# One hybrid encoder layer on one core: values of all heads at once, outputs kept turned, x turned by VectorE

## The chip, the core and the metric

The kernel runs on one core of a Trainium2 chip. TensorE (PE) multiplies, VectorE (DVE), ScalarE (ACT) and GpSimd (POOL) work element by element, each from a program of its own, and SyncE (SP) issues most of the DMA transfers. Engines wait for each other on semaphores; a wait stops everything that stands behind it on its engine. The metric is the time of one execution in microseconds (us), lower is better.

## What is computed

One encoder layer over 1024 tokens of width 1024, all in fp32. One projection feeds two branches: a bidirectional state space model (SSM, 32 groups of 16 channels, 64 complex states), and an attention of 8 heads whose queries come from a latent of 256 and whose keys and values come from a latent of 128 columns (MLA). After both come the output product, a layer norm, 64 experts of which each token takes 6, a shared expert and a second layer norm.

```python
proj = x @ w_in                                    # 1024 x (512 + 256 + 160)
s = gelu(s5_bidirectional(u, ...)); s = s * sigmoid(s @ w_glu + b_glu)
q = (rms_norm(c_q) @ w_uq)                         # 8 heads x (64 + 32 rotary)
kv = (rms_norm(c_kv) @ w_ukv)                      # 8 heads x (64 key + 64 value)
p = softmax((q_nope @ k_nope.T + q_rope @ k_rope.T) * 96 ** -0.5)
a = p @ v                                          # 1024 x (8 * 64)
x1 = layer_norm(alpha * x + concat([s, a]) @ w_o)
out = layer_norm(alpha * x1 + moe(x1))             # top 6 of 64 experts, one shared
```

## The kernel before

The engines' programs are written out by hand, so the order of instructions on each engine is the order of the code. There are four stages, one after the other.

**Project** (0 to 131.46 us, line 241). SP loads x in 8 tiles of 128 rows by 1024 columns, one transfer each (line 305), and the projection's columns of the weight behind the first tile. PE turns each tile in 8 blocks of 128x128 (`turn_x`, line 335) by multiplying with the identity in its transpose mode, one tile ahead of the products that use it; DVE and ACT copy a half of each turned tile out of PSUM into `xT`. Then come the products for the latents (line 368) and for the SSM inputs.

**Attend and scan** (131.46 to 509.7 us, line 575). Eight heads follow each other, and with each head four groups of the SSM. A head runs over 8 steps t, one tile of 128 queries each. In step t PE makes the scores of tile t + 2 (`scores`, L723), turns the probabilities of tile t in 8 blocks (L845), does a piece of SSM work or a part of the next head's preparation (`between`), and in odd steps multiplies values with the turned probabilities of the last two tiles (L855). ACT makes the exponentials (`exponent`, L897) and keeps their row sums in `total`; it copies the turned probabilities out of PSUM (L936). DVE takes the row maximum two tiles ahead (`top`, L983). The scores stand unnormalised; what the division by the row sum needs is done late: ACT copies the output pair to `oh` (`keep_pair`), PE turns it back to rows of queries (`turn_pair`, L777), and DVE multiplies it by the reciprocal of the sums into `k.o` (`finish`, L985). Beside this DVE runs the scans of the SSM (L1014) and ACT copies the SSM's convolution kernel out of PSUM (L911, L912), from which SP sends DMAs.

The next head's preparation has four parts, ("q", "q", "k", "v"), which are made in `part` (line 727) and placed by steps: the first query half behind step 3, the second in step 4, the keys in step 5 (L735) and the values behind step 5 (L739). For the query halves DVE also multiplies in the rotary part (`keep_rope`, L977), and the next part waits for that.

**Mix, norm and route** (509.7 to about 685 us, line 1129). PE turns each tile of `k.o` in four blocks (`turn_o`, line 1253) and ACT copies it to `oT` (`keep_oT`, line 1371); `mix` (line 1262) multiplies both branches with w_o; the norm and the routing follow by tile.

**Experts** (about 685 us to the end, line 1556). Weights stream through a ring of buffers, the last slot of which lies on `k.o`; the routed tokens are gathered, turned by DVE and multiplied.

## Time and profile before

| | |
|---|---|
| runs | 1537.32, 1537.36, 1539.86 us, median 1537.36 |
| profiled execution | 1540.41 us, span 1538.2 us |
| PE busy | 1418.5 us (92%), 5398 instructions |
| PE weight loads busy | 739.5 us (48%) |
| DVE busy | 784.5 us (51%) |
| ACT busy | 373.0 us (24%) |
| POOL busy | 613.6 us (40%) |
| DMA | 321.99 MB, mean 209 GB/s |

The shares are means over stages with different limits, so a stage has to be read from its own stretch. In the timelines PE's instructions of one line that follow each other are one row; their ends are modelled and overlap the next start a little, so the distance between two starts is the time that a row takes of PE, not its printed duration. A fp32 product is two instructions per block, a turn is one. The span starts with the first instruction; the execution's own time is 2.2 us longer.

### The profile page before, as it was taken

Reading aid. Unit: us, or ns where it says so; the run is one execution under the profiler, and the core shown is the slowest. Engines: PE = TensorE matmul, PEld = TensorE weight load, DVE = VectorE, ACT = ScalarE, POOL = GpSimd, SP = SyncE. Lnnn points to the kernel's source line nnn. Section 1 sums busy time; section 2 is a strip of 40 time slices with the busy share of each in tenths; the row PEclk is TensorE's granted clock in tenths of the full one; section 3 lists DMA queues with packets and bytes.
Section 4 is the critical chain, followed back from the end, with each engine's and each line's share of the span. In section 5 each row is a group of like instructions: output and inputs, shape, how many; then the busy total and the mean of one; then the engine's idle time right before and its main releaser. Section 6 shows DMA issues by size and latency. Waiting matters only on the chain.

```text
span 1538.2 us, 17542 instructions
## 1 busy us (share of the span) xinstructions
PE 1418.5 (92%) x5398; PEld 739.5 (48%) x5398; DVE 784.5 (51%) x1420; ACT 373.0 (24%) x745; POOL 613.6 (40%) x590
## 2 busy tenths in 40 slices
PE   7998899999998899999899999999999999999980
PEld 4544666766666445554344444444444444444430
DVE  1385788888888336885333233333333232333325
ACT  1313455555555312220001010100101010100115
POOL 0006455544440001343245554545555554545520
PEclk9999999999999899999999999999999999999995
DMA  9115110011103730124679999999999999999956
GB/s 259 31 41 68 15 20 17 14 19 19 33 17 116 260 137 15 42 80 172 239 256 358 364 368 367 359 359 374 360 373 362 367 361 366 365 365 368 312 124 232
DMA packets 111886, 321.99 MB, mean 209 GB/s; under 512 B 44006, under 2 KB 61054, under 8 KB 86882
## 3 DMA queue, kind: packets, MB, share of 16 engines
q1 hardware_dynamic: 88434, 261.99, 46.0%
q0 software_dynamic: 23408, 59.45, 15.9%
q8 instruction: 23, 0.38, 0.1%
q14 instruction: 21, 0.17, 0.0%
HBM read 276.45 MB, written 51.72 MB: 213 GB/s over the span
## 4 chain that ended last, share of the span: by engine, by line
DMA 40%; PE 5%; issue 4%; DVE 2%; POOLq 1%; ACT 0%; POOL 0%; ACTq 0%; SPq 0%
DMA sum_d<-moe_y,moe_idx 39%; PE moe_p_gu L1713 2%; PE moe_p_s L1749 2%; PE moe_p_y L1733 1%; DVE all_x_sb L1927 1%; DVE all_x_sb L1922 1%; DMA moe_xg<-x_d,moe_idx 1%; DMA all_x_sb<-sum_d 0%; POOLq L1655 0%; POOL moe_xg L1659 0%; POOL sum_d L1670 0%; POOLq L1696 0%; ACT moe_junk L1829 0%; DVE moe_y L1861 0%; POOLq L1656 0%
## 5 line engine op out<-in xcount | busy, mean ns | idle before, releaser
L1844 DVE STREAM_TRANSPOSE moe_xgT<-moe_xg 128x1024 f32<-128x1024 f32 x65 | 132.0, 2030 | 419.1 <-DMA moe_xg<-x_d,moe_idx 419.1
L1659 POOL DMA_INDIRECT moe_xg<-x_d,moe_idx x260 | 264.4, 1017 | 116.0 <-issue 60.5
L1733 PE MATMUL moe_p_y<-mixers_ring_b,moe_hT 128*128 128x512 f32 x520 | 233.9, 592 | 0.9 <-DVE moe_hT L1855 0.9
L1713 PE MATMUL moe_p_gu<-mixers_ring_b,moe_xgT 128*128 128x512 f32 x512 | 225.0, 592 | 0.0
L1670 POOL DMA_INDIRECT sum_d<-moe_y,moe_idx x65 | 105.8, 1627 | 244.5 <-DMA sum_d<-moe_y,moe_idx 207.4
L1781 ACT ACTIVATE moe_sig<-moe_p_gu 128x256 f32<-128x256 f32 x65 | 25.0, 384 | 588.8 <-PE moe_p_gu L1713 588.8
L1733 PEld LDWEIGHTS moe_p_y<-mixers_ring_b,moe_hT 128*128 128x128 f32 x520 | 98.7, 190 | 125.0 <-issue 123.9
L1713 PEld LDWEIGHTS moe_p_gu<-mixers_ring_b,moe_xgT 128*128 128x128 f32 x512 | 95.1, 191 | 107.1 <-issue 107.1
L1239 POOL DMA_INDIRECT slot_d<-all_entry,all_dest_i x48 | 48.5, 1010 | 225.8 <-DVE all_dest_i L1485 213.6
L723 PE MATMUL att_p_s<-latents_kT,att_qT 128*128 128x512 f32 x256 | 123.2, 604 | 1.0 <-ACT att_v L893 0.7
L1713 PE MATMUL moe_p_gu<-mixers_ring_a,moe_xgT 128*128 128x512 f32 x272 | 119.5, 592 | 0.0
L1713 PE MATMUL moe_p_gu<-mixers_o,moe_xgT 128*128 128x512 f32 x256 | 113.9, 598 | 0.9
L983 DVE TENSOR_REDUCE att_nmax<-att_p_s 128x1 f32<-128x1024 f32 x64 | 78.4, 1224 | 35.5 <-PE att_p_s L723 32.2
L223 POOL TENSOR_TENSOR all_x_sb<-all_x_sb 128x512 f32<-128x512 f32 x32 | 34.2, 1067 | 127.7 <-ACT all_x_sb L209 125.2
L936 ACT ACTIVATE att_prT<-att_p_t 128x512 f32<-128x512 f32 x128 | 69.5, 594 | 41.5 <-PE att_p_t L845 41.5
L1713 PEld LDWEIGHTS moe_p_gu<-mixers_ring_a,moe_xgT 128*128 128x128 f32 x272 | 50.6, 191 | 57.4 <-issue 57.4
L1713 PEld LDWEIGHTS moe_p_gu<-mixers_o,moe_xgT 128*128 128x128 f32 x256 | 47.3, 190 | 57.1 <-issue 57.1
L845 PEld LDWEIGHTS att_p_t<-all_const,att_pr 128*128 128x128 f32 x512 | 59.7, 142 | 29.2 <-issue 29.2
L855 PE MATMUL att_p_o<-att_prT,att_v 128*64 128x128 f32 x1024 | 65.6, 283 | 6.6 <-ACT att_prT L936 6.4
L897 ACT ACTIVATE att_pr<-att_p_s,att_nmax 128x1024 f32<-128x1024 f32 x64 | 70.9, 1108 | 2.3 <-DVE att_nmax L983 2.1
L1787 ACT ACTIVATE moe_y<-moe_p_y,shared_block_w 128x512 f32<-128x512 f32 x65 | 44.7, 688 | 100.6 <-PE moe_p_y L1733 99.3
L845 PE MATMUL att_p_t<-all_const,att_pr 128*128 128x128 f32 x512 | 67.1, 275 | 1.8 <-ACT att_prT L936 1.8
(327 smaller groups left out, 1947.4 us busy)
## 6 DMA issues: line engine op xcount, KB each, us to landing
mixers_ring_b<-in_we_down_dram SPq DMA_DIRECT2D x65, 1024.0 KB, 9.4
mixers_ring_b<-in_we_gate_dram SPq DMA_DIRECT2D x32, 1024.0 KB, 10.3
mixers_ring_b<-in_we_up_dram SPq DMA_DIRECT2D x32, 1024.0 KB, 16.1
mixers_ring_a<-in_we_gate_dram SPq DMA_DIRECT2D x17, 1024.0 KB, 10.1
mixers_ring_a<-in_we_up_dram SPq DMA_DIRECT2D x17, 1024.0 KB, 14.9
mixers_o<-in_we_gate_dram SPq DMA_DIRECT2D x16, 1024.0 KB, 10.1
mixers_o<-in_we_up_dram SPq DMA_DIRECT2D x16, 1024.0 KB, 16.2
all_x_sb<-in_x_dram SPq DMA_DIRECT2D x16, 512.0 KB, 8.8
```

Of the source, the lines that this page charges most:

```text
L723: last = nc.tensor.matmul(p_s[:, t % 2, half * 512:(half + 1) * 512], qT[:, u, t * P:(t + 1) * P], kT[:, u, half * 512:(half + 1) * 512], ...
L845: last = nc.tensor.transpose(p_t[:, j, :], pr[:, t % 2, j * P:(j + 1) * P], k.ident)
L855: last = nc.tensor.matmul(p_o[s * DV:(s + 1) * DV, 0:P], v[:, u, j, :], prT[:, s, j, :], start=(j == 0), stop=(j == T - 1))
L897: nc.scalar.activation(pr[:, t % 2, :], p_s[:, t % 2, :], ACT.Exp, bias=nmax[:, t % 2:t % 2 + 1], accum_out=total[:, t:t + 1]).then_inc(pr ...
L936: nc.scalar.activation(prT[:, t % 2, 4 * half:4 * half + 4, :], p_t[:, 4 * half:4 * half + 4, :], ACT.Copy).then_inc(pT_kept, 1)
L983: nc.vector.tensor_reduce(nmax[:, t % 2:t % 2 + 1], p_s[:, t % 2, :], AX.X, ALU.max, negate=True).then_inc(topped, 1)
L1239: nc.gpsimd.indirect_dma_start(k.slot_d[:, :], bass.IndirectOffsetOnAxis(ap=k.dest[:, n:n + 1], axis=0), k.entry[:, t, q, :], None).then_i ...
L1659: nc.gpsimd.indirect_dma_start(xg[:, u, g, :], None, x1_quarters, bass.IndirectOffsetOnAxis(ap=idx[:, c, g:g + 1], axis=0), bounds_check=N ...
L1670: nc.gpsimd.indirect_dma_start(k.sum_d[:, :], bass.IndirectOffsetOnAxis(ap=idx[:, c, NQ:NQ + 1], axis=0), y[:, u, :], None, compute_op=ALU ...
L1713: last = nc.tensor.matmul(p_gu[:, u, :], xgT[:, u, kk, :], k.moe_gu[v][:, :, kk * F:(kk + 1) * F], start=(kk == 0), stop=(kk == KD - 1))
L1733: last = nc.tensor.matmul(p_y[:, half * 512:(half + 1) * 512], hT[:, u, kk, :], k.moe_dn[v][:, kk * D + half * 512:kk * D + (half + 1) * 512],
L1844: nc.vector.transpose(xgT[:, u].rearrange("p k (g i) -> p g k i", g=NQ), xg[:, u].rearrange("p g (j k) -> p g k j", k=KD)).then_inc(x_turn ...
```

## The change

x is loaded in four transfers per tile: each takes a quarter of every row (256 columns, 1 KB) and lays it in 32 partitions, four rows to a partition, in such an order that one DVE instruction, which turns 32x32 blocks, gives the whole turned tile. PE's turns of x and the copies on DVE and ACT go. The values of all heads are made at the start of attention, in four pieces of two 128x512 products, and kept in `k.oT[1:4]` and `v_last`; the weight for that (`wv`) is loaded once, and the parts of a head become ("k", "q", "q"). The output of each pair of heads is written turned into the slot of `k.oT` that the values of an earlier pair have left. Since it is then not turned back, the division by the row sum moves ahead of it: DVE inverts each tile's sum (`invert`), ACT multiplies the identity by it (`weigh_up`), and PE multiplies the probabilities with that diagonal where it turned them with the identity. `turn_pair`, `finish`, `turn_o` and `keep_oT` go. PE's loop over heads is written out.

```diff
@@ load_heads, and in project: SP
-    eng.dma_start(k.wkv[:, u, :], k.w_ukv[0][:, bass.ds(h * (NOPE + DV), NOPE + DV)]).then_inc(k.head_in[u], 16)
+    eng.dma_start(k.wk[:, u, :], k.w_ukv[0][:, bass.ds(h * (NOPE + DV), NOPE)]).then_inc(k.head_in[u], 16)
...
-                sp.dma_start(k.x[:, t, :], xv[:, t, :]).then_inc(x_in[t], 16)
+                for q in range(NQ):
+                    sp.dma_start(k.x[q * QD:(q + 1) * QD, t, :].rearrange("i (g w) -> i g w", g=NQ),
+                                 xv[:, t, q * DQUART:(q + 1) * DQUART].rearrange("(g i) w -> i g w", g=NQ)).then_inc(x_in[t], 16)
...
+            sp.dma_start(k.wv[:, :, :], k.w_ukv[0].rearrange("p (h n) -> p h n", h=HEADS)[:, :, NOPE:]).then_inc(k.wv_in, 16)
@@ project: PE, then DVE
-            turn_x(0)
             for t in range(T):
-                if t + 1 < T:
-                    turn_x(t + 1)
-                pe.wait_ge(xT_dve, t + 1)
-                pe.wait_ge(xT_act, t + 1)
+                pe.wait_ge(x_turned, t + 1)
...
-                dve.wait_ge(x_turned, 2 * t + 1)
-                nc.vector.tensor_copy(xT[:, 0:4, t * P:(t + 1) * P], p_x[:, t % 2, 0:4, :]).then_inc(xT_dve, 1)
+                dve.wait_ge(x_in[t], 16 * NQ)
+                nc.vector.transpose(xT[:, :, t * P:(t + 1) * P].rearrange("p k (g i) -> p g k i", g=NQ),
+                                    k.x[:, t, :].rearrange("p (g j k) -> p g k j", g=NQ, k=KD)).then_inc(x_turned, 1)
@@ attend_and_scan: PE
-        PARTS = ("q", "q", "k", "v")
+        PARTS = ("k", "q", "q")
...
+            def all_values(t):
+                for s in range(2):
+                    place = p_t[:, 4 * s:4 * s + 4, :].rearrange("p j n -> p (j n)")
+                    last = nc.tensor.matmul(place, k.ckvT[:, (t + s) * P:(t + s + 1) * P],
+                                            k.wv[:, :, :].rearrange("p h n -> p (h n)"), start=True, stop=True)
+                last.then_inc(va_done, 1)
...
-                    if t and t % 2 == 0:
-                        turn_pair(pair - 1)
                     if t % 2:
                         pe.wait_ge(pT_kept, n * 2)
+                    pe.wait_ge(weighed, n + 1)
                     for half in range(2):
                         for r in range(4):
                             j = half * 4 + r
-                            last = nc.tensor.transpose(p_t[:, j, :], pr[:, t % 2, j * P:(j + 1) * P], k.ident)
+                            last = nc.tensor.matmul(p_t[:, j, :], pr[:, t % 2, j * P:(j + 1) * P], weigh[:, t % 2, :], start=True, stop=True)
                         last.then_inc(p_turned, 1)
...
-                                last = nc.tensor.matmul(p_o[s * DV:(s + 1) * DV, 0:P], v[:, u, j, :], prT[:, s, j, :],
+                                last = nc.tensor.matmul(p_o[s * DV:(s + 1) * DV, 0:P], values_of(hh, u, j), prT[:, s, j, :],
                                                         start=(j == 0), stop=(j == T - 1))
@@ attend_and_scan: ACT
+            def keep_values(t):
+                act.wait_ge(va_done, t // 2 + 1)
+                got = p_t[:, :, :].rearrange("p (s q) n -> p q s n", s=2)
+                nc.scalar.activation(k.oT[:, 1:4, t * P:(t + 2) * P].rearrange("p q (s n) -> p q s n", s=2), got[:, 0:3], ACT.Copy)
+                nc.scalar.activation(v_last[:, t * P:(t + 2) * P].rearrange("p (s n) -> p s n", s=2), got[:, 3], ACT.Copy).then_inc(va_kept, 1)
+
+            def weigh_up(n, t):
+                act.wait_ge(inverted, n + 1)
+                nc.scalar.activation(weigh[:, t % 2, :], k.ident, ACT.Copy, scale=rtotal[:, t:t + 1]).then_inc(weighed, 1)
...
-            def keep_pair(pair):
+            def keep_pair(hh, u, t, pair):
                 act.wait_ge(o_done, pair + 1)
-                nc.scalar.activation(oh[:, :], p_o[:, 0:P], ACT.Copy).then_inc(oh_kept, 1)
+                for s in range(2):
+                    last = nc.scalar.activation(oT[u * DV:(u + 1) * DV, bass.ds(hh * SEQ + (t - 1 + s) * P, P)], p_o[s * DV:(s + 1) * DV, 0:P], ACT.Copy)
+                last.then_inc(o_read, 1)
...
                         nc.scalar.activation(prT[:, t % 2, 4 * half:4 * half + 4, :], p_t[:, 4 * half:4 * half + 4, :], ACT.Copy).then_inc(pT_kept, 1)
+                    if following or t + 1 < T:
+                        weigh_up(n + 1, (t + 1) % T)
@@ attend_and_scan: DVE
-            def finish(ch, h, i):
-                dve.wait_ge(o_turned, h * NPAIR + i + 1)
-                ch.link(nc.vector.reciprocal(rtotal[:, i % 2, :], total[:, 2 * i:2 * i + 2]))
-                for s in range(2):
-                    last = nc.vector.tensor_scalar(k.o[:, 2 * i + s, bass.ds(h * DV, DV)], p_o[:, 256 + s * DV:256 + (s + 1) * DV],
-                                                   rtotal[:, i % 2, s:s + 1], None, ALU.mult)
-                last.then_inc(o_read, 1)
+            def invert(n, t):
+                dve.wait_ge(probs, n + 1)
+                nc.vector.reciprocal(rtotal[:, t:t + 1], total[:, t:t + 1]).then_inc(inverted, 1)
...
                     if following or t + 2 < T:
                         top(h * T + (t + 2), (t + 2) % T)
+                    if following or t + 1 < T:
+                        invert(h * T + (t + 1), (t + 1) % T)
@@ mix_norm_route: PE
-                for q in range(4):
-                    last = nc.tensor.transpose(p_o[:, q * P:(q + 1) * P], k.o[:, t, q * P:(q + 1) * P], k.ident)
...
-                        nc.tensor.matmul(p_m[:, t % 2, cols], oT[:, t % 2, kk, :], w_o[:, 4 + kk, cols], start=(kk == 0), stop=False)
+                        nc.tensor.matmul(p_m[:, t % 2, cols], k.oT[:, kk, t * P:(t + 1) * P], w_o[:, 4 + kk, cols], start=(kk == 0), stop=False)
```

PE in step 2 of a head, before (`att_p_s` scores, `att_p_o` the pair turned back, `att_p_t` turned probabilities, `att_p_p` the convolution kernel):

```order
L723 MATMUL att_p_s<-latents_kT,att_qT 128x512 [waits att_probs]
L723 MATMUL att_p_s<-latents_kT,att_qT 128x512
L777 MATMUL att_p_o<-all_const,att_oh 128x128 [waits att_oh_kept]
L845 MATMUL att_p_t<-all_const,att_pr 128x128 x8
L752 MATMUL att_p_p<-att_ed,att_bs 16x128 [waits att_ed_done,att_v_read]
L752 MATMUL att_p_p<-att_ed,att_bs 16x128 x3
```

The same step after the change:

```order
L716 MATMUL att_p_s<-latents_kT,att_qT 128x512 [waits att_probs]
L716 MATMUL att_p_s<-latents_kT,att_qT 128x512
L833 MATMUL att_p_t<-att_weigh,att_pr 128x128 [waits att_weighed]
L833 MATMUL att_p_t<-att_weigh,att_pr 128x128 x7
L748 MATMUL att_p_p<-att_ed,att_bs 16x128 [waits att_ed_done,att_v_read]
L748 MATMUL att_p_p<-att_ed,att_bs 16x128 x3
```

The pair's turn is gone, the eight turns read the diagonal `att_weigh` in place of the constant, and the first of them waits for it.

PE at the start of attention, before (`att_vs` the SSM's input weights, `latents_wkv` the head's key and value weights):

```order
L735 MATMUL att_p_s<-latents_ckvT,latents_wkv 64x512 x2
L739 MATMUL att_p_o<-latents_wkv,latents_ckvT 128x64 x8
L723 MATMUL att_p_s<-latents_kT,att_qT 128x512 [waits att_part_kept]
L723 MATMUL att_p_s<-latents_kT,att_qT 128x512 x3
L746 MATMUL att_p_p<-all_const,att_vs 128x128 [waits att_vs_done]
L746 MATMUL att_p_p<-all_const,att_vs 128x128 x3
L746 MATMUL att_p_p<-all_const,att_vs 128x128 [waits att_vs_done,att_vsT_kept]
L746 MATMUL att_p_p<-all_const,att_vs 128x128 x3
```

After, the same place on PE:

```order
L735 MATMUL att_p_t<-latents_wv,latents_ckvT 128x512 [waits proj_wv_in]
L735 MATMUL att_p_t<-latents_wv,latents_ckvT 128x512
L716 MATMUL att_p_s<-latents_kT,att_qT 128x512 [waits att_part_kept]
L716 MATMUL att_p_s<-latents_kT,att_qT 128x512 x3
L735 MATMUL att_p_t<-latents_wv,latents_ckvT 128x512 [waits att_va_kept]
L735 MATMUL att_p_t<-latents_wv,latents_ckvT 128x512
L742 MATMUL att_p_p<-all_const,att_vs 128x128 [waits att_vs_done]
L742 MATMUL att_p_p<-all_const,att_vs 128x128 x3
L735 MATMUL att_p_t<-latents_wv,latents_ckvT 128x512 [waits att_va_kept]
L735 MATMUL att_p_t<-latents_wv,latents_ckvT 128x512
```

The first head's eight value products are replaced by pieces of two wide ones, of which each but the first waits for ACT's copy of the piece before; a fourth follows.

ACT in step 3 of a head, before (`att_pr` exponentials, `att_prT` turned probabilities, `att_kd` and `att_ka` the convolution kernel's copies, which four rows each follow):

```order
L897 ACTIVATE att_pr,att_total<-att_p_s,att_nmax 128x1024 [waits att_topped]
L935 ISA
L936 ACTIVATE att_prT<-att_p_t 128x512 [waits att_p_turned]
L935 REGISTER_ALU
L936 ACTIVATE att_prT<-att_p_t 128x512 [waits att_p_turned]
L905 REGISTER_ALU
L911 ACTIVATE att_kd<-att_p_p 16x16 [waits att_k_done]
L912 ACTIVATE att_ka<-att_p_p 16x112
```

After:

```order
L893 ACTIVATE att_pr,att_total<-att_p_s,att_nmax 128x1024 [waits att_topped]
L933 ISA
L934 ACTIVATE att_prT<-att_p_t 128x512 [waits att_p_turned]
L933 REGISTER_ALU
L934 ACTIVATE att_prT<-att_p_t 128x512 [waits att_p_turned]
L889 ACTIVATE att_weigh<-all_const,att_rtotal 128x128 [waits att_inverted]
L901 REGISTER_ALU
L907 ACTIVATE att_kd<-att_p_p 16x16 [waits att_k_done]
L908 ACTIVATE att_ka<-att_p_p 16x112
```

The next step's diagonal stands behind the turned tile's copies and ahead of the convolution kernel's, and waits for DVE's reciprocal.

## Rows read from the trace of the kernel before

**Rows 1.** windows view: stretch, length, busy (xcount) per engine, clock, DMA share
```profile
core 0: us, PE busy (x) PEld busy (x) DVE busy (x) ACT busy (x) POOL busy (x), PEclk, DMA share, GB/s
146.98:196.11 49.13, 44.08 (x323) 30.68 (x321) 37.16 (x53) 25.31 (x56) 26.54 (x23) 0.97 0.31 29
285.78:330.93 45.15, 42.47 (x322) 29.36 (x321) 38.46 (x56) 25.54 (x57) 22.72 (x19) 1.00 0.09 16
509.70:685.00 175.30, 175.08 (x569) 91.28 (x570) 108.13 (x323) 40.78 (x52) 30.44 (x30) 0.99 0.27 100
730.00:1440.00 710.00, 682.85 (x1641) 300.42 (x1640) 244.43 (x321) 64.25 (x120) 361.33 (x369) 1.00 0.99 351
```

**Rows 2.** waits of PE, 146-510 us: waiter <- releaser: total, times, longest
```profile
PE att_p_p L731 <- DVE att_qT L977: 10.6, 7, 1.8
PE att_p_p L759 <- DMA mixers_ring_a<-u_d: 3.4, 1, 3.4
```

**Rows 3.** timeline of PE, middle head: start, duration, line, out<-in, xcount, idle
```profile
287.52 1.04 PE L845 MATMUL att_p_t<-all_const,att_pr 128*128 128x128 f32 x8
288.39 1.06 PE L759 MATMUL att_p_p<-mixers_ring_a,att_vsT 128*128 x8
289.29 1.88 PE L723 MATMUL att_p_s<-latents_kT,att_qT 128*128 128x512 f32 x4
```

**Rows 4.** the same timeline, later in the head: parts, scores and pair turn
```profile
303.65 1.98 PE L731 MATMUL att_p_p<-latents_cqT,latents_wq 128*128 128x512 f32 x4
...
317.34 2.00 PE L739 MATMUL att_p_p<-latents_wkv,latents_ckvT 128*128 128x64 f32 x16
319.18 1.94 PE L723 MATMUL att_p_s<-latents_kT,att_qT 128*128 128x512 f32 x4
320.95 0.27 PE L777 MATMUL att_p_o<-all_const,att_oh 128*128 128x128 f32 x1
321.06 1.04 PE L845 MATMUL att_p_t<-all_const,att_pr 128*128 128x128 f32 x8
```

**Rows 5.** timeline of DVE in the same head
```profile
300.00 4.19 DVE L1014 TENSOR_TENSOR_SCAN att_gr<-states_m,att_ra 128x128 f32<-128x128 f32 x4
304.31 1.22 DVE L983 TENSOR_REDUCE att_nmax<-att_p_s 128x1 f32<-128x1024 f32 x1
```

**Rows 6.** timeline of ACT, start of attention and the same head
```profile
143.02 1.11 ACT L897 ACTIVATE att_pr<-att_p_s,att_nmax 128x1024 f32<-128x1024 f32 x1 [2.10 <-DVE att_nmax L983]
...
301.58 0.16 ACT L911 ACTIVATE att_kd<-att_p_p 16x16 f32<-16x16 f32 x1
...
302.65 0.24 ACT L912 ACTIVATE att_ka<-att_p_p 16x112 f32<-16x112 f32 x1
```

**Rows 7.** timeline of PE at the start of attention
```profile
139.66 3.70 PE L723 MATMUL att_p_s<-latents_kT,att_qT 128*128 128x512 f32 x8 [0.69 <-ACT att_v L893]
...
146.51 0.63 PE L746 MATMUL att_p_p<-all_const,att_vs 128*128 128x128 f32 x4 [2.71 <-DVE att_vs L635]
```

**Rows 8.** timeline of PE in the last head
```profile
491.02 0.46 PE L768 MATMUL att_p_p<-mixers_ring_a,att_kt 128*128 128x128 f32 x2 [2.55 <-DVE att_gc L1022]
...
499.32 1.80 PE L845 MATMUL att_p_t<-all_const,att_pr 128*128 128x128 f32 x8 [1.84 <-ACT att_prT L936]
```

**Rows 9.** timeline of PE in the first stage
```profile
14.06 7.81 PE L368 MATMUL proj_p_c<-proj_w,proj_xT 128*128 128x416 f32 x16
...
34.66 1.05 PE L343 MATMUL proj_p_x<-all_const,all_x_sb 128*128 128x128 f32 x8
35.55 5.75 PE L368 MATMUL proj_p_c<-proj_w,proj_xT 128*128 128x416 f32 x16
```

**Rows 10.** timeline of SP's queue: start and length of the issues
```profile
2.39 4.62 SPq L305 DMA_DIRECT2D all_x_sb<-in_x_dram  x7
```

**Rows 11.** DMA issues of the first 28 us: count, KB each, us to landing
```profile
proj_w<-in_w_in_dram SPq DMA_DIRECT2D x1, 1664.0 KB, 9.3
```

**Rows 12.** the page, costliest groups (part 5): busy, mean ns, idle before
```profile
L1844 DVE STREAM_TRANSPOSE moe_xgT<-moe_xg 128x1024 f32<-128x1024 f32 x65 | 132.0, 2030 | 419.1 <-DMA moe_xg<-x_d,moe_idx 419.1
```

More of the change, by code:

```diff
@@ L334, in _ @@
         def _(pe):
-            def turn_x(t):
-                pe.wait_ge(x_in[t], 16)
-                if t >= 2:
-                    pe.wait_ge(xT_dve, t - 1)
-                    pe.wait_ge(xT_act, t - 1)
-                for half in range(2):
-                    for q in range(4):
-                        kk = half * 4 + q
-                        last = nc.tensor.transpose(p_x[:, t % 2, kk, :], k.x[:, t, kk::KD], k.ident)
-                    last.then_inc(x_turned, 1)
             def turn_c(t):
@@ L399, in _ @@
         def _(act):
-            for t in range(T):
-                act.wait_ge(x_turned, 2 * t + 2)
-                nc.scalar.activation(xT[:, 4:8, t * P:(t + 1) * P], p_x[:, t % 2, 4:8, :], ACT.Copy).then_inc(xT_act, 1)
             act.wait_ge(lam_in, 80)
@@ L773, in outputs @@
                 last.then_inc(y_done, 1)
-            def turn_pair(pair):
-                pe.wait_ge(oh_kept, pair + 1)
-                nc.tensor.transpose(p_o[:, 256:256 + P], oh[:, :], k.ident).then_inc(o_turned, 1)
             def between(hh, u, t, following):
@@ L818, in behind @@
                     part(h + 1, 1 - u, 0)
-                if t == 5 and following:
-                    pe.wait_ge(part_kept, kept + 3)
-                    part(h + 1, 1 - u, 3)
                 if t == 7 and following:
@@ L858, in head @@
                         behind(hh, u, t, following)
-                turn_pair(pair)
             pe.wait_ge(w_in[0], 64)
@@ L871, in _ @@
                 scores(0, 0, t)
-            for d in range(2):
-                if d:
-                    pe.wait_ge(vsT_kept, d)
-                turn_vs(0, d)
-            with pe.Fori(0, HEADS // 2 - 1) as hh:
-                for u in range(2):
-                    head(hh, u, True)
-            head(HEADS // 2 - 1, 0, True)
-            head(HEADS // 2 - 1, 1, False)
+            pe.wait_ge(va_kept, 1)
+            all_values(2)
+            turn_vs(0, 0)
+            for t in (4, 6):
+                pe.wait_ge(va_kept, t // 2)
+                all_values(t)
@@ L882, in _, with keep_part @@
+            pe.wait_ge(vsT_kept, 1)
+            turn_vs(0, 1)
+            pe.wait_ge(va_kept, NPAIR)
+            for h in range(HEADS):
+                head(h // 2, h % 2, h + 1 < HEADS)
         @block.scalar
         def _(act):
-            def keep_part(h, u, i, p_p=p_p):
+            def keep_part(h, u, i, p_p=p_p, place=None):
                 what = PARTS[i]
-                act.wait_ge(part_done, h * NP + (i + 1))
+                act.wait_ge(part_done, h * NP + ((i if place is None else place) + 1))
@@ L945, in head @@
                     if t % 2:
-                        keep_pair(pair)
-                    if following and t in (3, 5):
-                        keep_part(h + 1, 1 - u, 0 if t == 3 else 3)
+                        keep_pair(hh, u, t, pair)
+                    if following and t == 3:
+                        keep_part(h + 1, 1 - u, 0)
                     if following and t == 7:
@@ L955, in _ @@
             act.wait_ge(k.cT_read, T)
-            for i, bank in enumerate((banks[0], p_p, banks[1], p_o)):
-                keep_part(0, 0, i, bank)
-            exponent(0, 0)
-            for d in range(2):
-                keep_vsT(0, d)
+            act.sem_inc(o_read, 1)
+            for place, (i, bank) in enumerate(((1, banks[0]), (2, p_p), (0, banks[1]))):
+                keep_part(0, 0, i, bank, place)
+            act.wait_ge(k.u_out, 16 * 4)
+            keep_values(0)
+            exponent(0, 0)
+            keep_values(2)
+            keep_vsT(0, 0)
+            keep_values(4)
+            weigh_up(0, 0)
+            keep_values(6)
+            keep_vsT(0, 1)
             with act.Fori(0, HEADS // 2 - 1) as hh:
@@ L1041, in head @@
                 h = hh * 2 + u
-                ch = Chain(dve, own, h * NPAIR)
                 chs = Chain(dve, own_s, h * (STATE_LINKS + 2) + FIRST)
@@ L1252, in _ @@
         def _(pe):
-            def turn_o(t):
-                if t >= 5:
-                    pe.wait_ge(rank_read, t - 4)
-                elif t:
-                    pe.wait_ge(oT_done, t)
-                for q in range(4):
-                    last = nc.tensor.transpose(p_o[:, q * P:(q + 1) * P], k.o[:, t, q * P:(q + 1) * P], k.ident)
-                last.then_inc(o_turned, 1)
             def mix(t):
@@ L1320, in gate @@
                 last.then_inc(z_done, 1)
-            turn_o(0)
-            gate(0)
-            turn_o(1)
-            for m in range(1, 4):
+            for m in range(4):
                 gate(m)
             mix(0)
-            turn_o(2)
             mix(1)
```

98 lines of the change are left out of this document (40 added, 58 removed).

## The prediction, made before the changed kernel was run

> **What bounds the kernel now.** I read the stages first, by the busy times of stretches [rows 1]. From about 730 us to 1440 us the expert stage keeps the 16 DMA engines at a share of 0.99: it is a stream of weights, nothing in the change touches it, and what moves its start moves the end by as much. The change works ahead of that. There TensorE (PE) is busy for 42.47 of the 45.15 us of one attention head, at a granted clock of 1.00, and for 175.08 of the 175.30 us of the mixing stage, while VectorE (DVE) has 38.46 and ScalarE (ACT) 25.54 us in the same head [rows 1]. The second view is the list of waits: between 146 and 510 us PE waits longest for one thing, the rotary part of the next queries made by DVE, 10.6 us over 7 heads, and once 3.4 us for the SSM inputs [rows 2]. So a head is close to a plain sum of PE's instructions, and work put on PE there is paid in full.
>
> **The weighted turns** are the largest term. Each of 64 steps (8 heads x 8 query tiles) turns 8 blocks of probabilities. Today they are plain turns, one instruction each: 287.52 to 288.39 us, 0.87 us for 8 [rows 3]. The change makes them products with a diagonal of 1/total, so true fp32 matmuls. The nearest row has the same shape: the four products of L759, 128x128 stationary and 128 columns moving, are 8 instructions and last from 288.39 to 289.29, 0.90 us [rows 3]. Eight such products are 1.80 us, so a step pays 0.93 us, 7.4 us a head, 59.5 us in all. All of it lies on PE's own sequence.
> The Trainium skill, "TensorE: Matmul & The Clock Gate", Terms, says that the transpose mode is four times as fast for FP32; that speaks against this edit more strongly than the rows, which show 0.90 us for four products against 0.87 for eight turns, a factor of 2.07. By that rule the 59.5 us would be 64 x 3 x 0.87 = 167 us (an estimate from that page).
>
> **What PE loses per head.** The values of the next head: 317.34 to 319.18, 1.84 us. Four turns of the output pair at 0.11 us each (320.95 to 321.06): 0.44 us [rows 4]. The wait for the rotary part, 10.6/7 = 1.5 us [rows 2]: the first query half now follows the key part, which only ACT keeps, and the second waits for one rotary product with nearly a step in between. Sum 3.8 us.
>
> **The new wait.** Step n's turns wait for ACT to build the diagonal, ACT waits for DVE's reciprocal, and that stands behind the row maximum of the tile after. In most steps PE has its turns, a pair's output and the next scores (1.77 us, 319.18 to 320.95 [rows 4]) in between, and the diagonal is early. The critical place is step 3: a scan on DVE has just run 4.19 us, until 304.19, 18.4 us into a head that starts at 285.78 [rows 1, 5]. A maximum of 1.22 us [rows 5], reciprocal and diagonal follow; for the last two and the hand-overs I put 1.2 us (an estimate). Queued behind the diagonal on ACT are the copies of the convolution kernel (301.58 to 302.89 today, 1.3 us [rows 6]), for which PE's key part waits. So they end 18.4 + 1.2 + 1.2 + 1.3 = 22.1 us into the head. PE reaches its first part today at 303.65, 17.9 us in [rows 4]; with four steps' dearer turns and two pair turns less that is 17.9 + 3.7 - 0.2 = 21.4. The gap is 0.7 us, and nothing where the scan is early. Bounds 0 and 3 us a head; I take 0.6. DVE itself is relieved: two scalings and a reciprocal per pair go, eight one-column reciprocals come. ACT gets 8 diagonals and 4 more small copies, about 3 us on 25.54 in a head that has 45: covered.
> A middle head: +7.4 - 3.8 + 0.6 = **+4.2 us**, bounds +2.4 and +6. Heads 1 to 6: +25.2.
>
> **Start of attention.** PE made the first head's values in 2 us; now it makes all eight heads' in four pieces of two 128x512 products. A pair of tiles' scores, twice that shape twice over, takes 3.70 us for four products [rows 7], so a piece is 1.8 us, and 5 us more PE work in all. Each piece waits until ACT has copied the one before: 1024 columns, which cost 1.11 us in one instruction [rows 6], about 1.3 in two. Three pieces come after the first scores, at 3.1 us a round. Against this stands PE's wait of 2.71 us for DVE [rows 7], which the pieces fill. The first head starts about 5 us later, bounds 3 and 6. The 3.4 us that it waits for SSM inputs [rows 2] is then over; head 0 goes from 49.13 [rows 1] to 45.15 + 4.2 = 49.4: +0.2 (bounds -1, +2).
>
> **Last head.** It has no next head, so only 7.4 - 0.44 = 7.0 us come on; PE waits 2.55 us for DVE there, and at the end the clock is low (eight plain turns in 1.80 us [rows 8], twice 0.87). DVE's chain moves with PE, so I let 1.5 us of the wait absorb: +5.5, bounds 4 and 8.
>
> **Mixing stage.** 32 turns of the output go, the first four while PE waits for the gate anyway. 28 x 0.109 = 3.05 us (0.87/8 [rows 3]) come off a PE that never waits: -3.0.
>
> **First stage.** PE turned x, 8 turns per tile, 0.89 us (34.66 to 35.55); six of them stand between projection groups, 5.3 us [rows 9]. DVE takes over: the same operation on 128x1024 takes 2.03 us in the expert stage [rows 12], beside PE's 5.75 us of products per tile, so it is covered from the second tile on. The start is less clear. Today products begin at 14.06 us, after two tiles' turns, and the first group takes 7.81 instead of 5.75 us [rows 9]. Now they need the weight, which landed 9.3 us after its issue [rows 11], and one turned tile; but x comes in 32 transfers instead of 8, which took 0.66 us each to issue (7 in 4.62 [rows 10]), four of them ahead of the weight. I set the start at 13.9 us, and a slow first group as before: -0.2. Sum -5.5; bounds -8 (start at 11 us) and +2 (transfers of 1 KB runs into 32 partitions at a time late for two tiles). The later loads on that queue move back by 24 x 0.66 = 16 us, all needed much later.
>
> **Sum:** -5.5 + 5.0 + 0.2 + 25.2 + 5.5 - 3.0 = **+27.4 us**. The profiled execution took 1540.41 us, its span 1538.2; it becomes 1567.8. The median of the runs is 1537.36, 3.05 lower, so the forecast is 1537.4 + 27.4 = 1564.8, say **1564 us**, 1.7% slower. All ends at their bounds give +10 and +50, or 1547 and 1587; they are independent, so 1549 to 1581 for this case alone.
>
> **Rivals.**
> A, PE pays twice for each turn as rows 3 say: 1564. Chance 0.75.
> B, the diagonal paces the steps. If DVE's long pieces hold it back in three or four steps of each head, by 1 to 2 us each, some 4 us a head, 32 us, come on top: 1596. For it: DVE is busy 85% of a head and runs bursts of 4.19 us [rows 1, 5]. Against it: PE needs more time per step now, DVE less. Chance 0.09.
> C, the faster side. The second instruction of each product is hidden under the load of the next block, and 8 products cost what 8 turns cost. Then the 59.5 us fall away and the rest of the sum is -32.1: 1505. The point of decision is 59.5 - 27.4 = 32.1 us, 0.50 us a step, that is 0.171 us per weighted block, against 0.109 for a plain turn and 0.225 for a product [rows 3]. Against it: the loads between the products of L759 are the same as here. Chance 0.04.
> D, a product costs four turns, as a mechanism 64 x 2.61 = 167 us in place of 59.5: 1672. The rows speak against it, and the page on TensorE of the Trainium skill, as cited, for it. Chance 0.02.
> E, x arrives late. The first stage then loses 5 us instead of winning 5.5: 1575. For it: at 0.66 us each the 32 issues alone last 21 us [rows 10]; against it: the four of a tile are needed only every 5.75 us [rows 9]. Chance 0.08.
> Left: 0.02. That the change does not do what it says is excluded by the order of its instructions.
>
> **How the numbers follow.** The range reaches from A's low bound over E to A's high bound, 1548 to 1583; outside stay B, C, D and A's tails, about 0.2. Faster by over 0.2% (3 us, about what a measurement of this kernel can tell from no change) is C and a bit of the rest: 0.05. Within 0.2%: 0.03. Slower: 0.92.
>
> **What would show it.** In the profile of the changed kernel: the weighted turns as 1024 instructions, 1.8 us per step where PE does not wait; a middle head of 49 to 50 us; little PE waiting for the diagonal; the key part's wait of about a microsecond; projection ending near 126 us instead of 131.46; mixing 3 us shorter; the expert stage of the same length. I am wrong if the weighted turns take less than 0.171 us per block, or if heads do not lengthen because PE was waiting in a way that these views put down as busy.

## The result and the profile after

The changed kernel takes 1559.60 us (median of 4 runs, 1558.96 to 1564.47) against 1538.61 us before: the ratio is 1.0145, with a 95% interval of 1.0124 to 1.0167, so 19 to 26 us slower. The forecast was 1564 us, within 1548 to 1583. The profiled execution took 1564.47 us, its span is 1562.7 us, 24.5 us more than the span before. That execution is the longest of its four, 4.9 us over their median; the medians differ by 21.0 us, so the ledger below, which is read from the traces, adds up to somewhat more than the medians show.

The stretches of the changed kernel answer to [rows 1]; columns as there (length, busy time and instructions of each engine, granted clock, DMA share, GB/s). They are the start of attention, head 0, a middle head, the last head up to the first product of the mixing stage, and that stage up to the ranking of its last tile:

```profile
core 0: us, PE busy (x) PEld busy (x) DVE busy (x) ACT busy (x) POOL busy (x), PEclk, DMA share, GB/s
144.00:192.88 48.88, 47.32 (x364) 34.85 (x365) 35.07 (x51) 29.35 (x66) 21.78 (x19) 1.00 0.18 21
241.56:290.24 48.68, 47.22 (x366) 34.74 (x365) 34.97 (x51) 29.78 (x67) 21.59 (x19) 1.00 0.09 16
484.82:536.04 51.22, 41.78 (x338) 33.57 (x336) 31.14 (x47) 32.08 (x67) 0.00 (x0) 0.91 0.28 92
536.04:729.07 193.03, 191.82 (x607) 98.50 (x607) 125.58 (x402) 37.91 (x47) 42.54 (x42) 0.99 0.35 134
123.86:144.00 20.14, 16.86 (x47) 6.84 (x45) 14.10 (x23) 10.03 (x18) 19.21 (x17) 1.00 0.89 120
```

A middle head is 3.5 us longer than the one in [rows 1]; over heads 1 to 6 the mean goes from 44.84 us ((465.16 - 196.11)/6) to 48.66 ((484.82 - 192.88)/6). PE's busy time in it grows by 4.75 us, and its idle time falls from 2.68 to 1.46 us. Heads 1 to 6 together, in the kernel before and in the changed one:

```profile
196.11:465.16 269.05, 254.37 (x1923) 176.47 (x1921) 227.55 (x331) 151.87 (x336) 131.78 (x107) 1.00 0.10 20
192.88:484.82 291.94, 283.36 (x2186) 208.51 (x2185) 208.81 (x306) 178.75 (x403) 127.01 (x107) 1.00 0.09 18
```

The same milestones in both traces give the ledger:

| stretch | forecast | before | after | difference |
|---|---|---|---|---|
| first stage, to the first product of attention | -5.5 | 131.46 | 123.86 | -7.6 |
| start of attention, to head 0 | +5.0 | 15.52 | 20.14 | +4.6 |
| head 0 | +0.2 | 49.13 | 48.88 | -0.25 |
| heads 1 to 6 | +25.2 | 269.05 | 291.94 | +22.9 |
| last head, to the first mixing product | +5.5 | 45.84 | 51.22 | +5.4 |
| mixing stage, to the last ranking | -3.0 | 195.01 | 193.03 | -2.0 |
| sum | +27.4 | | | +23.05 |

Behind the last ranking the first product of the expert stage comes 23.06 us later too (739.94 and 763.00); the spans then differ by 24.5 us.

The waits of PE from 123 to 537 us (waiter, releaser, total, times, longest):

```profile
PE att_p_p L728 <- ACT att_ka L908: 6.0, 7, 1.0
PE mix_p_x L1306 <- DVE all_x_sb L559: 5.8, 1, 5.8
...
PE att_p_t L833 <- ACT att_weigh L889: 2.3, 1, 2.3
```

The rotary wait of [rows 2] is gone, and so is the one for the SSM inputs. In their place the key part waits in each of seven heads, and a wait for the diagonal itself is named only once, in step 7 of the last head. In a middle head PE's timeline shows the two sizes on which the forecast rests:

```profile
260.83 1.97 PE L841 MATMUL att_p_o<-att_prT,mixers_oT 128*64 128x128 f32 x32 [0.34 <-ACT att_prT L934]
263.67 1.08 PE L728 MATMUL att_p_p<-latents_ckvT,latents_wk 128*64 128x512 f32 x4 [0.86 <-ACT att_ka L908]
...
270.00 1.88 PE L716 MATMUL att_p_s<-latents_kT,att_qT 128*128 128x512 f32 x4
271.72 1.95 PE L833 MATMUL att_p_t<-att_weigh,att_pr 128*128 128x128 f32 x16
273.50 1.88 PE L724 MATMUL att_p_p<-latents_cqT,latents_wq 128*128 128x512 f32 x4
```

The 16 instructions of the weighted turns take 273.50 - 271.72 = 1.78 us, where eight plain turns take 0.87 [rows 3]. And the key part waits 0.86 us for the copies of the convolution kernel. Why, the timelines of DVE and ACT at the same place tell:

```profile
255.96 4.49 DVE L1017 TENSOR_TENSOR_SCAN att_gr<-states_m,att_ra 128x128 f32<-128x128 f32 x4
260.57 1.23 DVE L990 TENSOR_REDUCE att_nmax<-att_p_s 128x1 f32<-128x1024 f32 x1
261.71 0.15 DVE L994 RECIPROCAL att_rtotal<-att_total 128x1 f32<-128x1 f32 x1
```

```profile
260.18 0.60 ACT L934 ACTIVATE att_prT<-att_p_t 128x512 f32<-128x512 f32 x1 [0.30 <-PE att_p_t L833]
261.90 0.40 ACT L889 ACTIVATE att_weigh<-all_const,att_rtotal 128x128 f32<-128x128 f32 x1 [1.12 <-DVE att_rtotal L994]
262.21 0.16 ACT L907 ACTIVATE att_kd<-att_p_p 16x16 f32<-16x16 f32 x1
...
263.55 0.56 ACT L919 ACTIVATE mixers_oT<-att_p_o 64x128 f32 x2
```

The scan ends at 260.45, 18.9 us into the head; maximum and reciprocal follow; ACT, which had nothing else to wait for, stands 1.12 us for the reciprocal, with the eight copies behind it. These end at 263.5, 22.0 us into the head.

### The profile page after: what moved, and what is told of

Its sections match the earlier page's. It is cut to its first block, busy times and chain, and to the rows that moved or that the text cites. A ratio compares the mean times of both kernels' runs of the same rounds, so it can differ in the third digit from the quotient of the medians.

```text
span 1562.7 us, 17988 instructions
## 1 busy us (share of the span) xinstructions
PE 1449.8 (93%) x5670; PEld 773.3 (49%) x5670; DVE 773.0 (49%) x1388; ACT 404.2 (26%) x825; POOL 607.7 (39%) x590
## 4 chain that ended last, share of the span: by engine, by line
DMA 40%; PE 4%; issue 4%; DVE 2%; POOLq 1%; ACT 0%; POOL 0%; ACTq 0%; SPq 0%
DMA sum_d<-moe_y,moe_idx 40%; PE moe_p_s L1720 2%; PE moe_p_gu L1684 2%; PE moe_p_y L1704 1%; DVE all_x_sb L1898 1%; DVE all_x_sb L1893 1%; DMA moe_xg<-x_d,moe_idx 1%; DMA all_x_sb<-sum_d 0%; POOLq L1626 0%; POOL moe_xg L1630 0%; POOL sum_d L1641 0%; POOLq L1667 0%; ACT moe_junk L1800 0%; POOLq L1627 0%; DVE moe_y L1832 0%
## 5 line engine op out<-in xcount | busy, mean ns | idle before, releaser
L833 PEld LDWEIGHTS att_p_t<-att_weigh,att_pr 128*128 128x128 f32 x1024 | 125.3, 193 | 32.3 <-issue 32.3
L833 PE MATMUL att_p_t<-att_weigh,att_pr 128*128 128x128 f32 x1024 | 126.0, 277 | 2.3 <-ACT att_weigh L889 2.3
L1684 PE MATMUL moe_p_gu<-mixers_oT,moe_xgT 128*128 128x512 f32 x256 | 115.4, 604 | 0.7
L934 ACT ACTIVATE att_prT<-att_p_t 128x512 f32<-128x512 f32 x128 | 76.3, 597 | 70.6 <-PE att_p_t L833 70.3
L1684 PEld LDWEIGHTS moe_p_gu<-mixers_oT,moe_xgT 128*128 128x128 f32 x256 | 47.9, 192 | 57.7 <-issue 57.7
L626 POOL TENSOR_TENSOR att_vs<-states_pb,states_b 128x512 f32<-128x512 f32 x7 | 8.9, 1272 | 157.4 <-PE att_p_p L742 157.4
```

The costliest lines, as they stand in the source:

```text
L833: last = nc.tensor.matmul(p_t[:, j, :], pr[:, t % 2, j * P:(j + 1) * P], weigh[:, t % 2, :], start=True, stop=True)
L934: nc.scalar.activation(prT[:, t % 2, 4 * half:4 * half + 4, :], p_t[:, 4 * half:4 * half + 4, :], ACT.Copy).then_inc(pT_kept, 1)
L1684: last = nc.tensor.matmul(p_gu[:, u, :], xgT[:, u, kk, :], k.moe_gu[v][:, :, kk * F:(kk + 1) * F], start=(kk == 0), stop=(kk == KD - 1))
```

## The experiments

All are timed against the kernel before on the chip that they ran on.

**The price of a weighted turn.** Two kernels leave the diagonal out, and with it the division by the row sum: the first keeps the products, with the constant identity, the second makes plain turns of them.

```diff
@@ const_diag (weigh_up, invert and the wait for them are left out too)
-  last = nc.tensor.matmul(p_t[:, j, :], pr[...], weigh[:, t % 2, :], start=True, stop=True)
+  last = nc.tensor.matmul(p_t[:, j, :], pr[...], k.ident, start=True, stop=True)
@@ plain_turns
+  last = nc.tensor.transpose(p_t[:, j, :], pr[...], k.ident)
```

Expected of const_diag: 

> The changed kernel with the constant identity in place of the diagonal, still as fp32 products; reciprocals, diagonals and the wait for them are left out, and with them the division by the row sum. Read by its heads, since other values route tokens otherwise. Theory: the products themselves are the cost, so a middle head falls from 48.67 us only by the key part's wait of 0.9 us, to 47.8. Rival: the chain of reciprocal and diagonal paces the steps, and a head falls to 45 or less.

Expected of plain_turns: 

> As const_diag, but the eight products of a step are plain turns with the identity; the division by the row sum is left out. Theory: each step gets shorter by 1.78 - 0.87 = 0.91 us, so a middle head falls by 7.3 us against const_diag, to 40.5 us. Rival: VectorE with some 34 us of work a head and its bursts becomes late, and a head stays at 43 us or more.

A middle head of const_diag, then one of plain_turns, in the same columns as above:

```profile
238.35:285.95 47.60, 47.01 (x367) 34.74 (x365) 34.38 (x43) 27.13 (x59) 21.54 (x19) 1.00 0.09 17
```

```profile
225.08:265.80 40.72, 39.72 (x302) 26.97 (x301) 36.56 (x44) 25.99 (x59) 22.40 (x19) 1.00 0.09 17
```

Without reciprocal, diagonal and wait a head is 47.60 us, 1.07 below 48.67: the chain does not pace the steps. With plain turns it is 40.72, another 6.9 us: that is the price of the products, 0.86 us a step on average (0.91 where PE waits for nothing). The totals are 1554.27 and 1499.68 us (2 runs each), 54.6 us apart over 64 steps. Both theories hold, and both rivals fall; PE is still busy for 39.72 of 40.72 us, so what was taken off it came off the head.

**Where the new wait comes from.** One line moved (the code of step 3, written out):

```diff
@@ diag_later: ACT, step 3
-  weigh_up(n + 1, t + 1)
   keep_kernels(h, 3 - t)
+  weigh_up(n + 1, t + 1)
```

Expected of diag_later: 

> The changed kernel with one line moved: in step 3 ScalarE makes the next step's diagonal behind the copies of the convolution kernel, not ahead of them. Theory: the key part's wait (6.0 us over 7 heads) comes from these copies being queued behind a diagonal that waits for VectorE's scan; it goes, and the diagonal is still early for step 4. A middle head falls from 48.67 to 47.8 us, the whole by 6 us, to 1553.6 us. Rival: the wait is for the copies' own 1.3 us, or PE then waits for the diagonal; no change.

Measured: 1552.05 us, ratio 1.0097 (1.0079 to 1.0114) to the kernel before. ACT, and PE at its key part:

```profile
258.69 0.16 ACT L907 ACTIVATE att_kd<-att_p_p 16x16 f32<-16x16 f32 x1
...
259.91 0.40 ACT L889 ACTIVATE att_weigh<-all_const,att_rtotal 128x128 f32<-128x128 f32 x1
```

```profile
260.65 1.03 PE L728 MATMUL att_p_p<-latents_ckvT,latents_wk 128*64 128x512 f32 x4
```

The copies start without a wait, the key part too, and a head is 47.60 us (239.57 to 287.17), just what it is with no diagonal at all; head 0 to the last head are 7.5 us shorter together (333.30 and 340.82). So in these seven heads the whole cost of the chain in the changed kernel is its place in ACT's queue. That is more than the 6 us expected from the view of waits: of the 1.07 us a head the profile counts 0.84 as PE's idle time and 0.22 as busy.

**The order of the parts alone.** The kernel before, with ("k", "q", "q", "v"):

```diff
@@ order_kqqv: PARTS, and DVE's rotary products moved with them
-        PARTS = ("q", "q", "k", "v")
+        PARTS = ("k", "q", "q", "v")
```

Expected: 

> The kernel before with the parts of a head in the order keys, query half, query half, values, and nothing else. Theory: PE's wait for the rotary part (10.6 us over 7 heads) goes and nothing takes its place: 1538.6 - 10.6 = 1528 us, a middle head of 43.3 us instead of 44.8. Rival: the key part, now first, waits for ScalarE's copies of the convolution kernel as it does in the changed kernel (0.9 us a head), and half of the gain is given back: 1533 us.

Measured: 1524.85 us, ratio 0.9911 (0.9895 to 0.9928). A middle head:

```profile
235.95:278.85 42.90, 42.12 (x321) 29.30 (x321) 37.24 (x56) 25.24 (x56) 22.07 (x19) 1.00 0.09 17
```

PE's idle time in it is 0.78 us, where it was 2.68 [rows 1]; the rotary wait in that head was 1.75. Over heads 1 to 6 the mean is 43.20 us against 44.84. These are PE's waits there, in the kernel before and then here:

```profile
PE att_p_p L731 <- DVE att_qT L977: 9.7, 6, 1.8
PE att_p_o L855 <- ACT att_prT L936: 4.5, 12, 0.5
```

```profile
PE att_p_o L855 <- ACT att_prT L936: 4.5, 12, 0.4
```

The rotary wait went, 1.6 us a head, and the waits for the turned probabilities stayed as they were. Nothing took its place in these heads (one rotary wait of 1.9 us is left, in head 0), so the rival falls: without a diagonal in ACT's queue the key part does not wait. Of the 13.6 us the heads explain 11.3. In its profile the first stage, which has the same code as before, ended at 129.15 us, not 131.46; the edit cannot have made that difference, and 1.6 us of it are the clock's (see the first stage below).

**x by VectorE alone**, in the kernel before. The edit is the part of the diff on x.

Expected: 

> The kernel before with one part of the change alone: x in quarter rows, turned by VectorE. Theory: the first stage is a sum of PE's instructions behind the weight's arrival, so it ends near 124 us instead of 131.5, as in the changed kernel, and the 7.6 us pass through all later stages: 1538.6 - 7.6 = 1531 us. Rival: the first head's wait for the SSM inputs (3.4 us before) grows by what the stage wins, since these come over the queue that now has 24 transfers more; then 3 to 4 us remain, 1535 us.

Measured: 1531.63 us, ratio 0.9967 (0.9951 to 0.9982). The first product of attention comes at 123.3 us, the last head starts 7.9 us earlier than before, and PE waits 2.8 us for the SSM inputs where it waited 3.4 [rows 2]:

```profile
PE att_p_p L745 <- DMA mixers_ring_a<-u_d: 2.8, 1, 2.8
```

The wait did not grow and the gain passes through, so the rival's mechanism falls. The size is less sure than the sign: of the 7.9 us in the traces 1.6 are the clock's in the trace of the kernel before (see the first stage below), and the interval allows 3 to 7.5 us.

**Values by head**, in the changed kernel: the part "v" comes back behind step 5, and the four wide pieces go.

Expected: 

> The changed kernel with the values of each head made by a part of its own, as before, and not all at once. Theory: each of seven heads gets 1.84 us longer (50.5 us), the start of attention 4.6 us shorter: +8.3 us, 1568 us. Rival: the head's part stands beside waits that it fills, so the heads lengthen by half, and the sum is near nought or a gain of 1 us.

Measured: 1568.89 us, ratio 1.0206 (1.0188 to 1.0223). A middle head, and its start of attention:

```profile
240.68:291.11 50.43, 49.01 (x382) 36.54 (x381) 34.94 (x51) 30.24 (x68) 21.56 (x19) 1.00 0.09 16
122.96:138.46 15.50, 11.47 (x46) 5.81 (x45) 12.77 (x22) 5.94 (x9) 14.73 (x13) 1.00 0.74 121
```

Heads 1 to 6 are 1.8 us longer each, the start 4.6 us shorter (15.50 and 20.14). From the first product of attention to the first of the mixing stage it is 420.50 us where the changed kernel has 412.18: making all values at once is worth some 8 us, as the theory said, far less than the weighted turns cost.

**The division put elsewhere.** If the products are the cost, outputs can stay turned only if the division goes behind the turns. Their columns are queries then, so the factor has to lie along the columns. late_division makes it from one plain turn a pair:

```diff
@@ late_division: DVE, PE, DVE (ACT keeps the pair in oh as in the kernel before)
+  nc.vector.reciprocal(rtotal[:, :, :], total[:, 2 * i:2 * i + 2].unsqueeze(2).to_broadcast([P, 2, DV]))
+  nc.tensor.transpose(p_o[:, 256:256 + P], rtotal[:, :, :].rearrange("p s n -> p (s n)"), k.ident)
+  tt(oT[u * DV:(u + 1) * DV, ...], oh[rows, 0:P], p_o[rows, 256:256 + P], ALU.mult)   # rows of s = 0, 1
```

Expected of late_division: 

> The changed kernel with plain turns, and the division put behind them at the cost of one turn a pair: VectorE writes the reciprocals of a pair's sums 64 wide (128x128), PE turns that block, and VectorE multiplies the kept pair of outputs by it. It computes the whole. Theory: PE's products are what the change pays, so it keeps the gain of plain turns less 0.11 us a pair: a middle head of 40.7 + 0.44 + some waits, 41.5 us, and a total of 1559.6 - 8 x 7.1 = 1503 us, 2.3% under the kernel before. Rival: the new VectorE work (three instructions a pair, 1 us) and the turned block's wait make VectorE late; heads of 43.5 us, 1519 us.

Measured: 1516.26 us, ratio 0.9857 (0.9837 to 0.9877): under the kernel before, but 13 us over the theory. The profiled execution is the longest of its four (1520.92 us); its heads last 41.8 to 44.3 us. One of 44.3, then lines of DVE and PE from the same trace:

```profile
228.46:272.78 44.32, 40.92 (x306) 27.37 (x305) 41.73 (x57) 24.99 (x55) 22.27 (x19) 1.00 0.08 16
```

```profile
228.41 1.82 DVE L627 TENSOR_TENSOR att_cross<-states_pw,states_c 128x576 f32 x1
...
239.33 0.94 DVE L992 RECIPROCAL att_rtotal<-att_total 128x128 f32<-128x128 f32 x1
...
443.16 0.75 DVE L627 TENSOR_TENSOR att_cross<-states_pw,states_c 128x576 f32<-128x576 f32 x1
```

```profile
236.19 1.16 PE L755 MATMUL att_p_p<-mixers_ring_a,att_vsT 128*128 128x128 f32 x8 [1.49 <-DVEq L1015]
```

DVE is now busy for 41.73 of 44.32 us and PE waits 1.49 us for it. The rival fits, in its mechanism and near its numbers (heads 1 to 6 are 43.2 us on average, where it said 43.5): a reciprocal of 128x128 takes 0.94 us, and I had put a whole pair's new work at 1 us.

late_division_w issues the projection's weight ahead of x. Expected: 

> As late_division, with the projection's weight issued ahead of the first quarter rows of x and not behind them. Theory: the first products wait for that weight (12.8 us in the changed kernel), which was issued behind four transfers of 1.8 us in all, so they start 1 to 2 us earlier and the end moves with them. Rival: x, now behind 1.66 MB of weight, lands later, and the start does not move or moves back by some us.

Measured: 1516.48 us, ratio 0.9866 (0.9847 to 0.9886), the same. Products start at 15.30 us, behind DVE's first turn, where in late_division they started at 13.08, behind the weight: the rival. Attention starts 2.0 us later (125.36 and 123.39). The total does not show it, because the heads, whose code is the same, last 42.6 us on average in this trace and 43.2 in that one; heads that DVE holds back differ from one execution to the next.

Two ways to relieve DVE take the reciprocal of two columns only (0.15 us):

```diff
@@ late_division_mm: PE widens by a repeated stationary column
+  nc.tensor.matmul(p_o[s * DV:(s + 1) * DV, 256:256 + P], rtotal[:, s:s + 1].to_broadcast([P, DV]), k.ident, ...)
@@ late_division_act: ACT widens at the end of an odd step, PE turns as in late_division
+  nc.scalar.activation(rwide[:, :, :], rtotal[:, :].unsqueeze(2).to_broadcast([P, 2, DV]), ACT.Copy)
```

Expected of late_division_mm: 

> As late_division, but VectorE takes the reciprocal of the two columns only (0.15 us for one in the changed kernel, against 0.94 us for the 128x128 block in late_division), and PE widens and turns it in one go: two fp32 products per pair, with a reciprocal column repeated 64 times as the stationary side and the identity as the moving one. Theory: in late_division VectorE was the late engine (41.7 of 44.3 us of a head), so 0.8 us less a pair, 3.2 us a head, brings a head to 41.2 to 41.8 us and the total to 1516.3 - 8 x 2.7 = 1495 to 1502 us. Rival: the other new VectorE work, the two products of a pair, holds PE back as much; the total stays above 1510 us.

Expected of late_division_act: 

> As late_division_mm, but ScalarE copies the reciprocals of a pair 64 wide behind each odd step, and PE turns that block in one plain turn. Theory: ScalarE has the time (25 of 44 us a head), so the total is within 3 us of late_division_mm's. Rival: ScalarE's wait for VectorE's reciprocal stands ahead of the next exponentials and costs 0.3 us a pair and more: 10 us above late_division_mm.

Measured: late_division_mm 1512.17 us, ratio 0.9828 (0.9811 to 0.9846), all its middle heads 42.59 us; late_division_act 1502.69 us, ratio 0.9770 (0.9754 to 0.9786), heads of 41.30 us. Each one's middle head:

```profile
229.77:272.36 42.59, 41.84 (x318) 27.54 (x316) 37.76 (x56) 24.80 (x56) 22.45 (x19) 1.00 0.10 18
```

```profile
226.96:268.26 41.30, 40.47 (x306) 27.42 (x305) 37.95 (x56) 25.51 (x60) 22.47 (x19) 1.00 0.10 18
```

DVE falls by 4 us in both. With mm PE pays it back: its four instructions a pair stand at 0.37 us (262.03 to 262.40 in the trace) in place of 0.11, and PE is busy 1.4 us more than with act. I expected 1495 to 1502 us there and was 10 us off: I had not priced the two products, the very thing that this study is about. ACT had the time. But late_division_act is not within 3 us of late_division_mm, nor 10 us above it as its rival had it; it is 9.5 us below, 9.0 of which are seven heads of 1.29 us less. late_division_act is 2.3% under the kernel before and, by the two ratios, 3.7% under the changed kernel, with the whole computation.

## Why the prediction was right, and where its terms were off

**The weighted turns** carried the forecast, and their size was right: 0.91 us a step against 0.93. That a fp32 product costs about twice a plain turn could be read from the nearest row, since L759 has the same shape [rows 3]. const_diag and plain_turns show it in isolation. The Trainium skill's page "TensorE: Matmul & The Clock Gate", Terms, gives the transpose mode a factor of four for FP32; here it is 1.78/0.87 = 2.05, and the measurement decides.

**What PE loses per head** was nearly right. Over heads 1 to 6 its busy time a head rises from 42.40 to 47.23 us, by 4.83, where 7.4 - 1.84 - 0.44 gave 5.1. Its idle time falls from 2.45 to 1.43 us, by 1.02, where -1.5 + 0.6 gave 0.9. Together 3.8 us, where 4.2 were forecast; so most of the miss lies in the busy time, and half of that in the price of the turns (7.25 us a head between const_diag and plain_turns, not 7.4).

**The new wait** was at the place that the prediction named, between a scan on DVE and the copies on ACT, of which the working gave the end at 22.1 us into the head (measured 22.0) and a gap of 0.7 (measured 0.86, and 1.07 a head by diag_later). I took 0.6 because a scan may be early; it is not, in any middle head.

**First stage**: the products of the latents end at 60.22 us instead of 66.15, so 5.9 us are the change's, against 5.5 forecast. Two errors met in that sum: the start moved by 1.2 us, not 0.2, and the products took 4.7 us less, not 5.3. They start when the weight lands:

```profile
12.82 47.56 PE L356 MATMUL proj_p_c<-proj_w,proj_xT 128*128 128x416 f32 x128 [12.82 <-DMA proj_w<-in_w_in_dram]
60.22 20.76 PE L380 MATMUL proj_p_u<-proj_xT,proj_w 128*128 128x512 f32 x48
```

The other 1.7 us of the 7.6 arose later in the stage, in code that the change doesn't touch. Four turns and the product group behind them, in the kernel before and then in the changed one:

```profile
113.85:122.82 8.97, 8.97 (x20) 4.32 (x21) 2.62 (x10) 2.08 (x2) 0.00 (x0) 0.81 0.01 2
```

```profile
107.89:115.22 7.33, 7.33 (x21) 3.46 (x21) 2.62 (x10) 2.10 (x2) 0.00 (x0) 1.00 0.00 0
```

In the one trace of the kernel before the granted clock stood at its lower level, 1.2 GHz, for a part of this stretch, and that cost 1.64 us. In order_kqqv, where the code of this stage is the old one, the stretch took 7.33 us as well. So these 1.64 us belong to that execution and not to the change. x came in time; rival E did not happen.

**Start of attention** was right (+4.6), and values_by_head confirms both sides of the trade.

**Last head**: +5.4 is the number, but not quite the mechanism. PE's busy time in this stretch grows by 5.9 us (41.78 and 35.89), and its idle time falls by 0.5, where I had let 1.5 go from 7.0. This is the stretch in the kernel before:

```profile
465.16:511.00 45.84, 35.89 (x282) 26.34 (x281) 33.52 (x55) 27.26 (x55) 0.00 (x0) 0.91 0.32 104
```

PE's wait for DVE's gated outputs fell from 2.55 to 0.31 us, which is the part that I had let it absorb. Ahead of the turns of step 7 PE waits 2.3 us, and the view names the diagonal; but 1.84 us stood there before [rows 8], and const_diag, which has no diagonal, has 2.05, so the diagonal adds only some 0.3. Behind the last product PE then waits 5.8 us for DVE's element-wise work ahead of the mixing stage, where it had waited 3.4 and 0.2 around four turns. This work on DVE follows PE's: with plain turns the stretch is 5.7 us shorter (44.87, and 50.60 in const_diag), with the same 5.8 us of waiting. So the price of the turns passes through here too, and the right sum came from waits that I had not reckoned and that offset each other.

**Mixing stage**: -2.0 instead of -3.0. The turns went as reckoned: behind the first product group the stage lasts 183.93 us where it had 187.00, which is 3.07 less (the kernel before, then the changed one):

```profile
519.01:706.01 187.00, 185.78 (x619) 97.57 (x617) 120.26 (x393) 38.75 (x51) 42.64 (x42) 1.00 0.32 122
545.14:729.07 183.93, 182.72 (x592) 94.56 (x590) 120.17 (x393) 35.22 (x44) 42.54 (x42) 1.00 0.32 122
```

The missing 1.1 us lie in that first group, in the changed kernel first and in the kernel before next:

```profile
536.04:545.14 9.10, 9.10 (x16) 3.94 (x17) 5.40 (x9) 2.69 (x3) 0.00 (x0) 0.76 0.97 378
```

```profile
511.00:519.01 8.01, 8.01 (x16) 3.58 (x17) 5.40 (x9) 3.17 (x4) 0.00 (x0) 0.87 0.99 387
```

It takes 9.10 us at a mean granted clock of 0.76 against 8.01 at 0.87: part of the group ran at the lower level of 1.2 GHz in both. PE had idled 5.8 us ahead of it, and 3.4 and 0.2 before, but that is not shown to be the reason. order_kqqv and x_only have the old code at this place and the same idle time of 3.4 and 0.2 us, and there the group took 9.47 and 9.19:

```profile
496.52:505.99 9.47, 9.47 (x16) 4.01 (x17) 5.39 (x9) 3.17 (x4) 0.00 (x0) 0.73 1.00 384
```

```profile
503.64:512.83 9.19, 9.19 (x17) 3.93 (x17) 5.39 (x9) 3.17 (x4) 0.00 (x0) 0.76 0.98 386
```

So the 1.1 us are within what this group differs by from one execution to the next.

**The sum.** The forecast was 4 us over the median, well inside its range. In the ledger its largest misses are heads 1 to 6 (22.9 us where 25.2 were forecast) and the first stage (-7.6 where -5.5 were forecast, 1.6 of it the clock in one trace). One step of the working does not come out: added as independent, the bounds of its terms give about 1553 to 1578 us, not 1549 to 1581; the measured time lies in both. The forecast had the expert stage unchanged; in the traces it is 1.4 us longer, which no run explains.

**The rivals.** B is excluded by const_diag and diag_later (1.07 us a head, not 4), C by the 0.22 us per weighted block, D by the same, E by the first stage.

## To carry to other kernels

A scaling that is folded into a turn is not free: it makes a plain turn a product, and where the engine that turns is the bound, that factor counts in every block, while the same scaling behind a reduction to fewer blocks costs a fraction (one turn a pair of tiles here, in place of 16 dearer ones). A change that bundles several edits should be costed and run by its parts: here three parts were worth some 6, 8 and 11 us and one cost 55. A short wait set into an engine's queue is priced by what stands behind it, and moving it behind that may be all that is needed.

## What I had not expected of the hardware

A reciprocal on DVE of 128x128 took 0.94 us, six times the 0.15 us of one column, while a row maximum over 1024 columns takes 1.22: some 6 ns a column against 1.2. The Trainium skill's page "VectorE: DVE Perf Modes", section "First, the fixed hardware budget", tells that the reciprocal is an iterative divide with a repeat count of 8. No run here shows that this is the cause: the factor is some 5, and the input of the wide reciprocal was a repeated column each time.

In late_division one and the same DVE product of 128x576, of the same two tiles, took 1.82 us at 228.41 and 0.75 us at 443.16 (above). POOL worked at the first and had nothing left to do in the last head, where the second stands:

```profile
227.95 1.67 POOL L628 TENSOR_TENSOR att_vs<-att_vs,all_x_sb 128x512 f32<-128x512 f32 x1
```

In the changed kernel the same product began ahead of POOL's instruction. There it took 0.75 us, and POOL's took 1.31 us, where it takes 1.06 in late_division:

```profile
238.70 0.75 DVE L627 TENSOR_TENSOR att_cross<-states_pw,states_c 128x576 f32 x1
```

```profile
239.06 1.31 POOL L626 TENSOR_TENSOR att_vs<-states_pb,states_b 128x512 f32<-128x512 f32 x1 [26.22 <-PE att_p_p L742]
```

The Trainium skill's page "GPSIMD Engine Reference", section "Specifications", says that GpSimd's access to SBUF is shared with VectorE and contended by DVE instructions with two SBUF inputs; this product has two, and the trace agrees. No run here moves POOL's work alone, so the cause is argued, not shown.
